# Gate products two tiles behind the v products with three accumulators, and a routing with gathered gates, numbered tile tables and compares by VectorE

## The edit

In the v stage the gate product of a tile follows the v product of the next but one, and a third accumulator is used. The fourth-last tile is gated by VectorE, the next two by GpSimd, the last by VectorE; the sums of the third-last stand between that norm's steps of the last tile. The work for the sample rows is spread over three tiles.

In the routing, GpSimd makes, during the projection stage, the combination weights of each token (`comb`) and running counts of the selected pairs (`cum`); the weights are stored behind the rows of x1, which become 1040 wide, so that the gather brings the gates. The counts are accumulated over the running counts by TensorE. Tile numbers are found by rounding in floating point, and both choices are treated in one instruction. The one-hot tables of tiles and rows are float32r; ScalarE multiplies the tiles' by the token numbers; only one list is produced. SyncE stores the last weights ahead of the first expert weights, and loads the down weights only when the first gather has landed. A value of a new row of the tile table tells where a tile's gates stand.

```diff
-            LAG = 3
+            LAG = 2
+            BY_POOL = (CH - 3, CH - 2)
+            pg.append(pw)
...
                 def gate(c):
                     pe.wait_ge(v_norm, c + 1)
-                    if c >= 2:
-                        pe.wait_ge(gated, c - 1)
+                    if c >= 3:
+                        pe.wait_ge(gt_set, (c - 2) * HA)
                     for h in range(HA):
-                        mm = t.matmul(pg[c % 2][:, h, :], vn[:, c % 4, h * P:(h + 1) * P], wst[:, h, :], start=True, stop=True)
+                        mm = t.matmul(pg[c % 3][:, h, :], vn[:, c % 4, h * P:(h + 1) * P], wst[:, h, :], start=True, stop=True)
...
-                for c in range(CH - 4):
-                    gate_tile(c, c % 4)
+                for c in range(CH - 3):
+                    gate_tile(c)
                     if c < len(rest):
                         table_step(*rest[c])
-                    norm_tile(c + 4, c % 4)
+                    norm_tile(c + 2, (c + 2) % 4)
...
-                for c in range(CH - 4, CH):
-                    gate_tile(c, c % 4)
+                norm_tile(CH - 1, (CH - 1) % 4, lambda: gate_sums(CH - 3))
+                gate_sums(CH - 2)
+                gate_tile(CH - 1)
...
+            def combine(gp, ch, lo, n):
+                at = slice(lo, lo + n)
+                for k, one in enumerate((oh1, oh2)):
+                    ch.mark(gp.tensor_tensor(part_k[:, k, 0:n], one[:, at, :], gate_k[:, k, at].unsqueeze(2).broadcast_to([P, n, E]), ALU.mult))
+                ch.settle()
+                by_rank = comb[:, at, :].rearrange("p t (j g) -> p t g j", g=EG)
+                return gp.tensor_tensor(by_rank, *(part_k[:, k, 0:n].rearrange("p t (g j) -> p t g j", g=EG) for k in range(2)), ALU.add)
...
+                def count(step):
+                    lo, n = CHOICES[step]
+                    gp.wait_ge(chosen, list(CHOICES).index(step) + 1)
+                    combine(gp, ch, lo, n).then_inc(comb_set, 1)
+                    for t in range(lo, lo + n):
+                        ch(gp.tensor_tensor(cum[:, t + 1], cum[:, t].bitcast(F32), msk[:, t].bitcast(F32), ALU.add))
...
+                sp.wait_ge(comb_set, 1)
+                sp.dma_start(x1_dram[LAST * P:SEQ, D:].rearrange("(t p) e -> p t e", p=P), comb[:, LAST:CH, :]).then_inc(comb_in, 16)
+                sp.dma_start(x1_dram[SEQ:, D:], comb[0:NS, CH, :]).then_inc(comb_in, 16)
                 for e in range(2):
                     gate_up(e)
                 for e in range(2):
+                    raw_landed(e)
+                sp.wait_ge(xg_in[0], 16)
+                for e in range(2):
                     down(e)
...
+                ch(stt(pos[:], first[:].unsqueeze(1).broadcast_to([P, TILES, E]), float(P), pre, ALU.mult, ALU.add))
+                ch(tt(mine[:], oh12[:], pos[:].unsqueeze(1).broadcast_to([P, 2, TILES, E]), ALU.mult))
+                ch(rd(red[:], mine[:], axis=AX, op=ALU.add))
+                ch(ts(tilef[:], red[:], 1.0 / P, ROUND, ALU.mult, ALU.add))
+                ch(ts(tilef[:], tilef[:], -ROUND, None, ALU.add))
+                stt(rowf[:], tilef[:], -float(P), red[:], ALU.mult, ALU.add).then_inc(rowf_set, 1)
...
+                ts(g_idx[:], p_ls[:, :], -1.0, 0.0, ALU.add, ALU.max).then_inc(lists_set, 1)
+                ts(lst[:], p_ls[:, :], -1.0, None, ALU.add).then_inc(lst_set, 1)
...
-                    v.scalar_tensor_tensor(hh[:, b, :], pg[b][:, 1, :], gates[:, bass.ds(i, 1)], sl[:, b, :], ALU.mult,
+                    v.scalar_tensor_tensor(hh[:, b, :], pg[b][:, 1, :], xg_all[:, bass.ds(at, 1)], sl[:, b, :], ALU.mult,
                                            ALU.mult).then_inc(h_set, 1)
...
+                    at = dve.value_load(tab[0:1, 5, bass.ds(i, 1)], min_val=D, max_val=GS * XW - 1)
...
+                act.wait_ge(hot_set, 2)
+                for c in range(TILES):
+                    nc.scalar.mul(hot[:, :, c, :], hot[:, :, c, :].bitcast(F32), id1[:, c:c + 1]).then_inc(hot_ids, 1)
                 act.wait_ge(raw_ready, 1)
                 high(1)
...
-                idle_products(48)
+                idle_products(18)
                 for k in range(2):
-                    pe.wait_ge(row_set, k + 1)
-                    pe.wait_ge(ids_put, (1, 3)[k])
-                    pe.wait_ge(gates_put, (TILES, TILES + BY_ACT)[k])
                     for c in range(TILES):
-                        mm = t.matmul(p_ls[:, :, :].rearrange("p a b -> p (a b)"), rowhot[:, k, c, :],
-                                      tilehot[:, k, c].rearrange("p a b -> p (a b)"), start=(k == 0 and c == 0),
-                                      stop=(k == 1 and c == TILES - 1))
+                        pe.wait_ge(hot_ids, c + 1)
+                        pe.wait_ge(row_set, 2 * k + (c >= ROW_PARTS[1][0]) + 1)
+                        mm = t.matmul(p_ls[:, :], rowhot[:, k, c], hot[:, k, c], start=(k + c == 0), stop=(k == 1 and c == TILES - 1))
                 mm.then_inc(list_prod, 1)
...
-                idle_products(32)
+                idle_products(24)
```

More of the change, by code:

```diff
@@ L1026, in _, with normalise @@
                 table_step(2)
-                def normalise(src, n, b, var, rstd, ready, out):
+                def normalise(src, n, b, var, rstd, ready, out, between=None):
                     ch.mark(v.bn_stats(st[0:n, b, :], src))
@@ L1033, in normalise, with norm_tile @@
                     v.tensor_scalar(rs[0:n, b, 0:1], ag[0:n, b, 1:2], EPS, None, ALU.add).then_inc(var, 1)
+                    if between:
+                        between()
                     dve.wait_ge(rstd, ready)
                     return v.tensor_scalar(out, src, ag[0:n, b, 0:1], rs[0:n, b, 1:2], ALU.subtract, ALU.mult)
-                def norm_tile(c, b, first=False):
+                def norm_tile(c, b, between=None):
                     dve.wait_ge(v_gelu, c + 1)
-                    if not first:
+                    if c >= 4:
@@ L1056, in gate_tile @@
-                    ch.settle()
+                        v.scalar_tensor_tensor(gt[:, c % 2, h * P:(h + 1) * P], pg[c % 3][:, h, :], g_col[:, h:h + 1],
+                                               gate_b[:, h, :], ALU.mult, ALU.add).then_inc(gt_set, 1)
+                def gate_tile(c):
+                    gate_sums(c)
                     part = ya[:, tile_at(c)]
-                    v.tensor_tensor(part, gt[:, b % 2, :].rearrange("p (h l) -> p h l", h=HA), part, ALU.mult).then_inc(gated, 1)
@@ L1611, in hybrid_step @@
         i48, i128 = sb("i48", [P, NT], where=steady), sb("i128", [P, P], where=steady)
-        thr, id1, valid = (sb(n, [P, TILES], where=steady) for n in ("thr", "id1", "valid"))
+        id1, xslot = sb("id1", [P, TILES], where=steady), sb("xslot", [1, NT], where=steady)
         padrow, ones_e = sb("padrow", [P, NT], where=steady), sb("ones_e", [P, E], where=steady)
@@ L1617, in hybrid_step @@
         assert late_ones.at <= base
-        reset = sb("reset", [P, E, TILES], where=steady)
-        ones_f = sb("ones_f", [P, P], where=steady)
+        CHOICES = {6: (0, 4), 10: (4, 4), 13: (8, 3)}
+        LAST = sum(n for _, n in CHOICES.values())
+        comb = sb("comb", [P, TILES, E], where=steady)
+        cum = sb("cum", [P, LAST + 1, E], F32R, where=steady)
+        ones_f = sb("ones_f", [P, P], where=Place(nc, late.at))
         assert steady.at <= mixs_at + 2 * WA * 4
@@ L1638, in hybrid_step @@
             kept = Place(nc, k_lag_at)
-            oh1, oh2 = (sb(n, [P, TILES, E], where=kept) for n in ("oh1", "oh2"))
-            msk = sb("msk", [P, TILES, E], F32R, where=kept)
+            oh12 = sb("oh12", [P, 2, TILES, E], where=kept)
+            oh1, oh2 = oh12[:, 0], oh12[:, 1]
+            msk = sb("msk", [P, TILES + 1, E], F32R, where=kept)
             gate_k = sb("gate_k", [P, 2, TILES], where=kept)
@@ L1650, in hybrid_step @@
             live = sb("live", [P, 1], where=tmp_s)
+            part_k = sb("part_k", [P, 2, SEL, E], where=Place(nc, early_at))
+            assert 2 * SEL * E * 4 <= cb_at - early_at
             RG = P // 4
             w_r = sb("w_r", [P, KD, RG], where=tmp_s)
-            late_d = Place(nc, late.at)
+            late_d = Place(nc, late.at + P * 4)
             rq, fold = sb("rq", [P, P], where=late_d), sb("fold", [P, E], where=late_d)
@@ L1713, in stores @@
                     sp.wait_ge(x1_set, p + 1)
-                    sp.dma_start(x1_dram[rows, :], x1[:, b, :]).then_inc(x1_stored[b], 16)
+                    sp.dma_start(x1_dram[rows, 0:D], x1[:, b, :]).then_inc(x1_stored[b], 16)
                     sp.wait_ge(ax1_set, p + 1)
@@ L1750, in _ @@
                         units_out(p - 2)
+                    if p - 2 in CHOICES:
+                        lo, n = CHOICES[p - 2]
+                        sp.wait_ge(comb_set, list(CHOICES).index(p - 2) + 1)
+                        sp.dma_start(x1_dram[lo * P:(lo + n) * P, D:].rearrange("(t p) e -> p t e", p=P),
```

(102 more changed lines are left out.)

158 lines of the change are left out of this document (66 added, 92 removed).

## The computation

```python
proj = x @ w_in
u = gelu(proj[..., :512])
v = layer_norm(gelu(proj[..., 512:1024]), ln_v_g, ln_v_b)
# for each chunk of 128 tokens and each of 4 heads of 128 channels
y_a = u * (einsum('hlm,bcmhp->bclhp', tril(w_s), v) + b_s)
...
scores = sigmoid(x @ w_router)
biased = scores + router_bias
# group with the largest sum of its two best, then the two best experts in it
gates = top_s / top_s.sum(-1)
comb = (one_hot(top_idx, 16) * gates[..., None]).sum(1)
for e in range(16):
    h = silu(x @ w_gate[e]) * (x @ w_up[e])
    out = out + comb[:, e:e+1] * (h @ w_down[e])
```

## The kernel as it stood

| | us or share |
|---|---|
| median of three runs | 1255.07 |
| lowest, highest | 1253.5, 1257.7 |
| the profiled execution's own time | 1253.81 |
| its span | 1252.2 |
| PE busy | 1183.6 (95%) |
| DVE busy | 893.8 (71%) |
| ACT busy | 529.7 (42%) |
| POOL busy | 483.7 (39%) |
| mean granted TensorE clock | 0.975 |

### Its profile

How to read it: one execution, slowest core, us unless ns; L and a number is a source line. 1 busy time by engine, 2 the same in 40 slices (tenths; PEclk the granted TensorE clock), 3 DMA queues, 4 the chain that set the end, 5 groups by cost and what they waited for, 6 DMA issues and landing times. The chain is left out here.

```text
span 1252.2 us, 23480 instructions
## 1 busy us (share of the span) xinstructions
PE 1183.6 (95%) x7101; PEld 991.6 (79%) x7102; DVE 893.8 (71%) x1913; ACT 529.7 (42%) x880; POOL 483.7 (39%) x584
## 2 busy tenths in 40 slices
PE   7999999999979989999998589999999999999976
PEld 6999999978768847888887578888888888888842
DVE  3466898468879774467777757777777777778766
ACT  4132111211003571223241335666666666666666
POOL 3107881110031105323222233555555445545446
PEclk9999999999989989999999789999999999999988
DMA  8689884685358672467796656999988889756496
GB/s 241 216 310 281 290 248 132 173 258 196 137 156 280 215 256 84 154 210 257 254 317 245 242 212 195 293 315 256 318 280 260 246 278 314 200 131 167 86 319 252
DMA packets 136711, 290.34 MB, mean 232 GB/s; under 512 B 47522, under 2 KB 65010, under 8 KB 125380
## 3 DMA queue, kind: packets, MB, share of 16 engines
q1 hardware_dynamic: 118276, 225.96, 52.1%
q0 software_dynamic: 17328, 61.41, 20.3%
q10 hardware_dynamic: 1040, 2.10, 0.4%
HBM read 178.10 MB, written 111.33 MB: 231 GB/s over the span
## 5 line engine op out<-in xcount | busy, mean ns | idle before, releaser
L2445 DVE TENSOR_TENSOR wgu<-w_raw,wgu (+1 forms) x192 | 229.9, 1220 | 85.4 <-ACT wgu L2548 85.0
L2711 PE MATMUL p_gu<-wgu,xg_high 128*128 x768 | 245.3, 401 | 8.0 <-DVE xg_low L2438 4.5
L2548 ACT CAST wgu<-w_raw x188 | 192.7, 1052 | 57.7 <-issue 52.8
L2711 PEld LDWEIGHTS p_gu<-wgu,xg_high 128*128 128x128 f32 x768 | 140.7, 190 | 41.9 <-issue 15.1
L2711 PE MATMUL p_gu<-wgu,xg_low 128*128 x384 | 151.1, 393 | 0.0
L2310 POOL TENSOR_TENSOR spare_e<-nothing 128x1 f32<-128x1 f32 x48 | 46.5, 969 | 216.4 <-DVE yo L2464 216.4
L2311 POOL DMA_INDIRECT acc_rows<-yo,si x48 | 112.3, 2339 | 8.6 <-issue 8.4
L2032 PE MATMUL p_out<-w_out_high,mixt_high 128*128 128x512 f32 x256 | 101.7, 397 | 0.0
L2032 PE MATMUL p_out<-w_out_high,mixt_low 128*128 128x512 f32 x256 | 100.4, 392 | 0.0
L2032 PE MATMUL p_out<-w_out_low,mixt_high 128*128 128x512 f32 x256 | 100.4, 392 | 0.0
L2711 PEld LDWEIGHTS p_gu<-wgu,xg_low 128*128 128x128 f32 x384 | 72.5, 189 | 15.5
(11 more groups left out here) (509 smaller groups left out, 2854.1 us busy)
## 6 DMA issues: line engine op xcount, KB each, us to landing
w_raw<-in_w_gate SPq DMA_DIRECT2D x16, 1024.0 KB
w_raw<-in_w_up SPq DMA_DIRECT2D x16, 1024.0 KB
wd_high<-w_down_high SPq DMA_DIRECT2D x16, 1024.0 KB
wd_low<-w_down_low SPq DMA_DIRECT2D x16, 1024.0 KB
ya_u<-in_w_down SPq DMA_DIRECT2D x38, 256.0 KB, 4.6
w_down_low<-ya_r SPq DMA_DIRECT2D x38, 256.0 KB, 5.9
acc_rows<-ax SPq DMA_DIRECT2D x18, 512.0 KB, 7.3
xin<-in_x_prompt SPq DMA_DIRECT2D x16, 512.0 KB, 5.9
```

The costliest lines, as they stand in the source:

```text
L2445: low = tt(wgu[:, slot, 1, at], raw[:, slot, at], wgu[:, slot, 0, at].bitcast(F32), ALU.subtract)
L2548: nc.scalar.copy(wgu[:, slot, 0, at], raw[:, slot, at]).then_inc(hi_set, 1)
L2711: mm = t.matmul(pg[b][:, :, :], x[:, b, k, :], w[h][:, k], start=(k == 0 and x is xh and h == 0), stop=(k == KD - 1 and x is xl))
```

## On the chip

The edit saved 0.73% of the run time.

The changed kernel takes 1244.96 us (median of four runs, 1244.62 to 1248.65) where the kernel before takes 1254.31 us (median of four, 1253.5 to 1257.7). The ratio is 0.9927, with a 95% interval of 0.9913 to 0.9942: about 9.4 us less. The profiled execution took 1248.65 us, with a span of 1247.0 us. The time falls in the range that was given, and 5.5 us above the predicted value.

A forecast was written before the change was run, and what follows sets the result against it. TensorE, busy 95% of the span, was taken to bound the kernel. Gains of 3.7 us (v stage) and 13.1 us (routing), 16.8 us together, less 1.3 us given back, led to 1239.5 us, between 1232 and 1247.

The forecast's parts named there:

- The end of the v stage: Last gate products' wait for GpSimd: three accumulators and a lag of two end the stage at 357.4 us, 3.7 us less.
- The v products before that end: Earlier products of the v stage: they keep their pace, as VectorE has some slack there; no gain counted.
- The routing up to the lists: Routing: row compares end near 717.4 us, and the lists near 718.4 instead of 730.0.
- From the lists to the first expert product: End of routing: subtractions (4.7 us) and first tile's turning stay, tables shorten about 1 us; first expert product about 727.7.
- the 13.1 us that were forecast: Whole routing seam: the first expert product starts at about 727.7 us instead of 740.8, 13.1 us earlier.
- The expert loop stays bound by TensorE: Expert loop after the routing: TensorE still bounds it; no gain or loss was counted for it.
- The rival named with the forecast: Expert steps: VectorE's additional register load and wider gathered rows add 0.4 us to each of 48, 19 us; slower 0.04.
- the 1.3 us: Given back for first loads queuing behind the gates' stores and for a lower clock after short idle stretches.

## Review

### Why the prediction was right on the direction and 5.5 us too low

**The cause of the 9.4 us.** Two seams between stages became shorter and the expert loop longer. The v stage became 5.8 us shorter: with the old v stage put back the changed kernel's ratio to the kernel before was 0.9973 (1251.4 us) and not 0.9927 (1244.96 us). From the routing's first product, the counts, to the first expert product it took 27.0 us and not 38.1 (35.1 in another execution of the same routing). The expert loop gave back 4 to 6 us, for one more register that VectorE reads in each step: without that read the changed kernel took 1240.55 us (ratio 0.9887), and with such a read the kernel before took 1257.74 us (ratio 1.0032).

**The end of the v stage: right, 3.5 us for 3.7.** The forecast took GpSimd's gating, for which the last gate products waited, out of the line. From the last v product to the next stage's first product it is 8.7 us and was 12.3; the waits of the last gate products for GpSimd are gone.

**The v products before that end: a term put at nothing.** The forecast let them keep their pace. They became faster: the kernel before lost 2.29 us within them, where TensorE waited for VectorE, which was busy with the sample rows, to free an accumulator. Between the first v product and the next stage it is 115.6 us instead of 120.7; the forecast had only the end of it. The wait was in the trace of the kernel before and was not counted.

**The routing up to the lists: right, by two misses that cancel.** The lists (the products that give each tile its token numbers) were forecast to end at 718.4 us and ended at 718.5. VectorE's row compares, which they need, ended at 715.5 rather than 717.4; the lists ended 3.0 us behind them rather than 1.0, with a granted clock of 0.50 from 716.6 us on. The gain comes from three things that the chain shows together and no run took apart: shorter products of the lists (6.43 us at a mean granted clock of 0.85, instead of 11.06), a shorter chain on VectorE, and lists that no longer wait for ScalarE to receive and split the first weights.

**From the lists to the first expert product: 2 us short.** The forecast gave this part 9.3 us and took the first tile's turning to be ready with its gather. It took 11.5 us: 24 idle products, at first at a granted clock of 0.50, that is 1.2 GHz, hold the turning until 726.5 us, while the gather has landed by 724.1. With 10 of them it took 9.2 us and the first expert product came 2.2 us earlier, as that reading says. But that kernel took 1245.51 us, no less, since the second tile's gather comes late and the second tile waits for it.

**The routing's gain of 11.1 us is the trace's, not a constant.** The forecast read 11.06 us for the list products of before as the price of plain f32. That trace had a mean granted clock of 0.69 under them (718.9 to 730 us). In another execution of the same routing they took 7.80 us at a clock of 1.00, and the stretch from the counts to the first expert product took 35.1 us. Against that one the routing gains 8.1 us, so some 3 of the 13.1 us that were forecast hung on the clock of one execution.

**"The expert loop stays bound by TensorE": this step failed.** TensorE stays the busiest engine of the loop (98.8% from 760 to 1160 us, and 99.1% before), but the forecast took from this that nothing is lost there, and the loop took 463.4 us for 457.7. The rival named with the forecast, an additional register load and wider gathered rows at 0.4 us a step together, had the cause in the first, at too high a price. The read costs 4.0 us over the 48 steps in the kernel before (interval 2.5 to 5.5 us), some 0.08 us each. In the changed kernel's trace the first step, where TensorE waits for VectorE, is 2.1 us longer than without the read: 0.5 us is a longer wait, and 1.6 us are products under a stretch at a granted clock of 0.50, which the kernel before has there too; that the read brings it is not shown. The wider rows cost nothing that the run with rows of 4096 bytes could show (0.9940, 0.9919 to 0.9960, against 0.9927).

**The sum.** 3.7 + 13.1 - 1.3 = 15.5 us were forecast. The traces give 5.1 + 11.1 - 5.7 = 10.5 us, less 2.3 us lost in the two stages between the v stage and the routing: 8.2 us, and 9.4 by the medians. The forecast had put nothing there, as GpSimd's counting in the second of them was to fit its idle time. All six traces with the changed routing take 341.6 to 342.9 us for these two stages, the two with the routing of before 340.1 and 340.6; which part of the change costs this, no run took apart. Of the 1.3 us, a part was for first weights that queue behind the gates' stores: they are issued 3.0 us later (705.5 us for 702.5), and nothing up to the first expert product waits for them.

**What stays open.** How VectorE's read comes to delay TensorE, in some steps and not in others. The last link is in the records of the reads. In the changed kernel, behind the first two tiles, 23 of 46 tiles have a late first product: it starts over 0.3 us behind the start of the product before it, where 0.23 us is usual, and so 0.1 to 0.7 us late. In all 23 TensorE's own second register read ended 0.64 to 0.68 us before that product and had taken 1.0 to 1.5 us, while VectorE's subtraction of the tile's turned rows, the last input, had ended 0.78 us or more before it (0.7 us in the steps on time). In the kernel before 12 tiles of 46 are late, with the read added 22. So by these records what a late product waited for last is TensorE's own read and not VectorE's result. Why that read ends later beside a VectorE that reads twice is not shown: it is hardly longer in the median (1.13 us for 1.09). Moving VectorE's read to the middle of the step took away the first step's 2.1 us and left the rest undecided.

### What to carry to other kernels

A loop that is 99% busy on one engine can still be lengthened by another engine's step: price an added register read as an instruction of its own on the engine that makes it, and look in the trace for the records of such reads on every engine, the bounding one's too: a view of waits can leave them out. When a term in a forecast comes from a seam, read every wait of the stage for the engine that bounds it, not only the last: the v stage hid 2.3 us in its middle. And before a seam's wait is shortened, ask what the next thing to wait for is: fewer idle products bought 2.2 us for the first tile, and the second tile's gather took them back.

### What the runs showed of the hardware that was not expected

Reads of registers from the tile table hold VectorE: from the last subtraction of a step to the first of the next it idled 1.9 us or more in 21 steps of 46 with one read (median 1.85 us, the kernel before), and in over four steps of five with two (median 2.2 us), both in the changed kernel and in the kernel before with the read added.

A read takes 0.3 us in one place and four times that in another. Of the reads by all engines between the second silu and the last, 125 overlapped a gather instruction of GpSimd in the changed kernel, and 106 of these took over 0.5 us (median 1.11 us); of the 256 others 40 did (median 0.30 us). In the kernel before it was 104 of 118 (median 1.10 us) and 26 of 216 (0.30 us). No run took the gather away from the reads, so that it is the cause is not shown.

GpSimd's copy of one index column, 0.19 us for the first gather, took 4.46 us for the second while VectorE ran four subtractions of 1024 columns (4.61 us), in all six traces of the changed routing. The Trainium skill, "SBUF — State Buffer", section "Who interferes with whom", says that a tensor_tensor with both inputs in SBUF contends with GpSimd's reads; the trace agrees, as the copy ends with the subtractions (725.31 and 725.26 us). The row compares of VectorE took 1.74 ns a column beside GpSimd's multiplications in the kernel before (3778 ns for 2176 columns) and 1.17 ns in the changed kernel, where GpSimd is idle then (1350 ns for 1152). The Trainium skill's rule in that section bears on this too. The output type changed with it, from f32 to float32r, but the compares of tile numbers, whose type changed as well, took 1.01 us for 816 columns before and 1.00 us after, each the first of two with GpSimd idle. That GpSimd is the cause is not shown: the second of them in the kernel before ran beside its multiplication for 0.7 us and was no longer.
